# An S5 half step issued before the lag products, SiLU units spread anew, GLU halves moved one RG-LRU period earlier

### What is the reference?

```python
h = rmsnorm(x, ln_g)
u_a, z_a, u_b, z_b, g_a, g_b = split(h @ w_in)
y_a, s5_new = s5_mixer(u_a, ...)        # complex diagonal scan, 32 groups x 64 states
y_a = gelu(y_a)
y_a = y_a * sigmoid(y_a @ w_glu + b_glu)            # GLU
p_a = (y_a * silu(z_a)) @ w_pa
xc, conv_new = causal_conv(u_b, ...)    # width 4
y_b, lru_new = rglru(xc, ...)           # h = a_t * h + g_t, gates by block-diagonal products
p_b = (y_b * silu(z_b)) @ w_pb
m = sigmoid(g_a) * p_a + sigmoid(g_b) * p_b
y = rmsnorm(x + m @ w_out, final_gain)
```

### What does the change do?

Three lists are edited; no instruction is added or taken away. The product and the VectorE step of `z(0, 0)` come before `kv`. Of the 13 `zb` units, one fewer stands ahead of `y(0, 1)`, one more ahead of `z(1, 2)`, two more ahead of `y(1, 1)`. The GLU halves of periods 2, 3 and 4 go to periods 1, 2 and 3; period 1 then has one `zc` unit for two, and period 4 two for one. In period 1 VectorE does its GLU half after the second cast, in the other periods after the second tap.

```diff
-ZCS = (0, 2, 1, 1, 1, 2, 2, 2, 0)
+ZCS = (0, 1, 1, 1, 2, 2, 2, 2, 0)
 GLU_Z = {(0, 2): (0, 0), (1, 2): (1, 0)}
-GLU_REC = {2: (1, 1), 3: (0, 2), 4: (1, 2)}
+GLU_REC = {1: (1, 1), 2: (0, 2), 3: (1, 2)}
...
+    yield "z", 0, 0
     yield "kv", 0, 0
-    yield "z", 0, 0
     yield "za", 2, 0
     yield "za", 3, 0
...
     yield "z", 1, 1
-    yield from zb_at("zb", 1, 4)
+    yield from zb_at("zb", 1, 3)
     yield "y", 0, 1
-    yield from zb_at("zb", 4, 5)
+    yield from zb_at("zb", 3, 4)
     yield "z", 0, 2
-    yield from zb_at("zb", 5, 8)
+    yield from zb_at("zb", 4, 6)
     yield "glu", 0, 0
-    yield from zb_at("zb", 8, 9)
+    yield from zb_at("zb", 6, 10)
     yield "z", 1, 2
+    yield from zb_at("zb", 10, 11)
     yield "y", 1, 1
     yield "shout", 0, 1
-    yield from zb_at("zb", 9, 12)
+    yield from zb_at("zb", 11, 12)
     yield "glu", 1, 0
...
                 tap(0, 1)
-                if k in GLU_REC:
+                if k in GLU_REC and k > 1:
                     glu(*GLU_REC[k])
...
                 tap(1, 2)
                 cast(1)
+                if k == 1:
+                    glu(*GLU_REC[k])
                 tap(2, 0)
```

### What did one profiled run look like?

One profiled execution on the slowest core, in us unless ns is written; L12 is line 12 of the kernel. 1 busy time (PEld: TensorE's weight loads), 2 busy tenths in 40 slices (PEclk: granted clock), 3 DMA queues, 4 the chain that ended last, 5 costly groups with the idle time before them and its releaser, 6 DMA issues.

```text
span 616.0 us, 10440 instructions; the slowest of 8 cores (611.4 to 616.0 us)
## 1 busy us (share of the span) xinstructions
PE 528.7 (86%) x3737; PEld 334.1 (54%) x3744; DVE 451.1 (73%) x589; ACT 321.7 (52%) x409; POOL 66.8 (11%) x116
## 2 busy tenths in 40 slices
PE   0268889898929889997999999599999999999994
PEld 0245578565516556554566656256666666655442
DVE  3587983999997668998999999857444444447775
ACT  3698480464305579996999999921111010123342
POOL 4501010020000001110111202101100310000000
PEclk9999995998967999997999999789999999999998
DMA  8977382067114043021131121105712771102884
GB/s 198 293 250 132 80 158 53 1 108 143 18 17 101 12 112 52 1 35 19 18 52 18 22 39 27 17 10 121 179 26 39 107 136 49 36 1 102 296 302 154
DMA packets 26467, 54.44 MB, mean 88 GB/s; under 512 B 3792, under 2 KB 11120, under 8 KB 26416
## 3 DMA queue, kind: packets, MB, share of 16 engines
q0 software_dynamic: 10048, 17.35, 18.7%
q1 hardware_dynamic: 15792, 35.86, 18.6%
q10 hardware_dynamic: 576, 0.56, 0.3%
HBM read 57.43 MB, written 13.14 MB: 115 GB/s over the span
## 4 chain that ended last, share of the span: by engine, by line
PE 54%; DVE 25%; issue 9%; ACT 6%; DMA 4%; SPq 1%; DVEq 0%; ACTq 0%
PE slot L622 21%; PE slot L768 10%; PE slot L758 9%; PE slot L749 5%; DVE R L1232 5%; DMA ybz_w<-x_all 4%; PE slot L656 4%; DVE R L1271 3%; DVE R L1263 2%; PE slot L674 2%; DVE R L1254 2%; DVE R L1188 1%; DVE R L1189 1%; PE slot L725 1%; DVE R L1171 1%
## 5 line engine op out<-in xcount | busy, mean ns | idle before, releaser
L622 PE MATMUL slot<-hT,ring 128*128 128x352 bf16 x1536 | 253.4, 323 | 19.9 <-ACT R L932 7.8
L622 PEld LDWEIGHTS slot<-hT,ring 128*128 128x128 bf16 x1536 | 152.7, 101 | 110.7 <-issue 25.9
L939 ACT ACTIVATE R<-slot 128x704 bf16<-128x704 f32 x24 | 18.2, 757 | 118.4 <-PE slot L622 112.8
L1232 DVE SCALAR_TENSOR_TENSOR R<-slot,fvec,R 128x704 f32<-128x704 f32 (+1 forms) x72 | 68.0, 951 | 13.1 <-ACT R L895 5.0
L758 PE MATMUL slot<-ybz_w,ring 128*128 128x352 bf16 x384 | 61.2, 312 | 0.0
L656 PE MATMUL slot<-hT,ring 128*128 128x356 bf16 (+2 forms) x384 | 60.6, 311 | 0.0
L768 PE MATMUL slot<-R 128*128 128x512 bf16 (+1 forms) x266 | 58.7, 379 | 0.3
L1333 POOL DMA_DIRECT2D ring<-w_in_h x40 | 21.4, 537 | 289.8 <-PE slot L622 162.7
L1291 DVE SCALAR_TENSOR_TENSOR R<-R,slot 128x352 f32<-128x352 bf16 x48 | 22.8, 516 | 40.4 <-PE slot L749 40.4
L656 PEld LDWEIGHTS slot<-hT,ring 128*128 128x128 bf16 x384 | 37.4, 98 | 20.0 <-issue 0.3
L758 PEld LDWEIGHTS slot<-ybz_w,ring 128*128 128x128 bf16 x384 | 37.5, 98 | 19.7
(11 more groups left out here) (181 smaller groups left out, 736.5 us busy)
## 6 DMA issues: line engine op xcount, KB each, us to landing
ring<-w_in_h POOLq DMA_DIRECT2D x40, 256.0 KB, 4.4
R<-x_all SPq DMA_DIRECT2D x17, 512.0 KB, 11.8
y_all<-R SPq DMA_DIRECT2D x9, 512.0 KB, 2.7
ybz_w<-x_all SPq DMA_DIRECT2D x8, 512.0 KB, 14.2
d_u<-R SPq DMA_DIRECT2D x3, 704.0 KB, 5.3
R<-d_u SPq DMA_DIRECT2D x24, 88.0 KB, 3.0
d_y<-R SPq DMA_DIRECT2D x3, 704.0 KB, 4.4
R<-d_y SPq DMA_DIRECT2D x24, 88.0 KB, 3.0
```

Of the source, the lines that this page charges most:

```text
L622: m = e.matmul(out[:, 512 * h:512 * h + HB], lhsT=w[:, kk, :], rhs=hT[:, kk, t0:t0 + HB], start=kk == 0, stop=kk == 7)
L1232: e.scalar_tensor_tensor(out=o, in0=tap_in(("ub", k, v), v, w), scalar=cw[w], in1=o, op0=ALU.mult, op1=ALU.add).then_inc(s_cv, 1)
```

### What were the times without the change?

| what | value |
|---|---|
| time, median of 3 | 618.6 us (618.35 to 619.44) |
| the profiled execution's own time | 617.68 us |
| its span, slowest core | 616.0 us |
| TensorE matmul busy | 528.7 us (86%) |
| VectorE busy | 451.1 us (73%) |
| ScalarE busy | 321.7 us (52%) |
| `y` to DRAM (`d_y<-R`), one transfer, issue to landing | 4.4 us |
| back from DRAM (`R<-d_y`), 8 transfers per unit, each | 3.0 us |

### Did it help?

Slower: a run takes 1.0% more time than it did.

The changed kernel takes 625.4 us (median of six executions, 621.9 to 627.3) against 619.3 us before, measured beside it. The ratio is 1.010, 95% interval 1.007 to 1.013: slower by about 6 us. In a few executions the cores of one die were granted a lower clock; the medians given here keep them, the ratios leave them out.

A forecast was written before the change was run, and what follows sets the result against it. VectorE was taken to set the pace from 102 to 390 us, with TensorE mattering where either engine waits for the other. The sum was 618.6 + 0.5 - 4 + 5 = 620.1 us; predicted 620, between 613 and 626.

The forecast's parts named there:

- the first S5 half step put ahead of kv: Start of S5: kv starts some 4 us later, saves a 1.9 us product; nothing or 0.5 us lost.
- 4 us gained at the end of S5: End of S5: two SiLU units move into TensorE's 8.21 us idle time, shortening VectorE's GLU waits; 4 us gained.
- 5 us lost in the RG-LRU periods: RG-LRU periods: later last taps in period 1, less what period 4 returns; an estimated 5 us lost.
- the GLU half put ahead of a SiLU unit in the same PSUM slot of period 1: Period 1: TensorE waits for VectorE's GLU until about 237 us instead of 229; last taps 6 to 8 us later.
- The periods after it: Period 4, freed of its GLU, was to return about 2.4 us.
- a part of the second wait stays: End of S5: part of VectorE's 3.30 us wait stays, as the next GLU half needs y's 13 us DRAM round trip.
- The bound on the other side: Period 1's stall is only VectorE's existing 1.91 us idling, both GLU waits vanish: about 612.5 us; faster by over 0.2%: 0.36.

### Why the direction was right and the size was not

The kernel was forecast slower, at 620 us (1.4 us over the 618.6 before, from 613 to 626), and is slower by 6 us, at 625.4. Three terms made the sum: 0.5 us lost by the first S5 half step put ahead of kv (the small products from which the lag products start), 4 us gained at the end of S5, 5 us lost in the RG-LRU periods. Two of the three were right in mechanism and nearly in size, the first was not. The sum of +1.5 us is smaller than the error of that term, so that the direction came out right owes something to luck.

**The main cause: the GLU half put ahead of a SiLU unit in the same PSUM slot of period 1.** This was named and nearly right in size: 5 us were forecast as lost, 6 to 8 in period 1 less 2.4 returned later. With the GLU halves and the period's units put back, everything else as changed, the kernel takes 618.9 us for 625.0, so the part costs 6.1 us (5.9 between the two kernels that have the half step back behind kv, 620.3 and 614.4). TensorE's stages take turns on two slots in program order, so the SiLU unit (a projection of 16 products) cannot start before the slot of the GLU half has been read. In the trace TensorE has to wait 5.11 us until VectorE has read the GLU half from the slot, and VectorE, held up behind it, idles 8.44 us where it idled 1.91. With only the order of the two swapped in that period, on TensorE and ScalarE, and the same work in it, the time is 619.4 us: the order in the shared slot makes 5.6 us of the loss, not the added GLU work. What ScalarE's new order did in this was not run by itself. The wait has a second price, the clock. These lines are the kernel after by stretches of time (from:to and length in us, then busy us and, as x, instructions of TensorE, its weight loads, VectorE, ScalarE, GpSimd, the granted TensorE clock, DMA share, GB/s):

```profile
228.30:231.20 2.90, 2.71 (x16) 1.42 (x16) 1.98 (x3) 2.18 (x3) 0.00 (x0) 1.00 0.00 0
231.20:236.20 5.00, 0.00 (x0) 0.00 (x0) 4.90 (x6) 4.08 (x3) 0.00 (x0) 0.85 0.00 0
236.20:241.00 4.80, 4.73 (x17) 2.42 (x18) 0.72 (x1) 0.00 (x0) 0.00 (x0) 0.50 0.00 0
```

The granted clock is 1.00 ahead of the wait and 0.50 behind it, which is 1.2 of 2.4 GHz, and the SiLU unit takes 4.85 us where it took 2.55 us with the order swapped. The Trainium skill (TensorE: Matmul & The Clock Gate, section on the HAM clock gate) says that an idle TensorE is put on half its clock; the trace agrees here, 0.50 behind 5.11 us of idling. The periods after it were to return 2.4 us; they returned 1.9 against the kernel with the GLU halves put back, 0.8 against the kernel before.

**The step that failed: the first half step ahead of kv was taken as free or 0.5 us of loss.** With it put back behind kv alone the kernel takes 620.3 us for 625.0, so it costs 4.7 us. The mechanism was right as far as it went: kv needs the slot that the half step fills, so it starts later and saves the product that stood behind it. By its own terms that is 4 us less 1.9, or 2.1; why only 0.5 of it should reach VectorE was not said. What the sum left out is the clock of kv itself. The kernel before, by stretches of time:

```profile
90.00:92.00 2.00, 2.00 (x20) 2.00 (x20) 1.23 (x1) 1.77 (x2) 0.00 (x0) 1.00 1.00 314
92.00:101.60 9.60, 9.60 (x49) 9.54 (x49) 0.00 (x0) 0.00 (x0) 0.00 (x0) 0.51 0.42 98
```

And the kernel after:

```profile
91.00:94.86 3.86, 0.54 (x18) 0.44 (x17) 3.09 (x6) 1.54 (x2) 0.00 (x0) 0.98 0.61 210
94.86:108.50 13.64, 13.64 (x64) 13.64 (x65) 12.16 (x22) 0.00 (x0) 0.00 (x0) 0.50 0.27 54
```

Before, kv had its first 2 us at the full clock and took 11.8 us; after, it follows a wait, has half the clock from its first product and takes 13.8, on every one of the eight cores (before: 11.1 to 12.8). The two gate units (SiLU of branch a) behind it take 6.55 us for 6.07. In means over the eight cores, counted from the end of the transposes that come before both: kv starts 4.2 us later, as forecast, runs 2.0 us longer, and what stands between it and the lag products is 1.4 us shorter (the product of 1.9 us no longer there, less the slower gate units). So the lag products start 4.8 us later. Some 0.9 us of that were slack, since VectorE had still been busy with its first half step, and 3.9 us reach VectorE (4.3 by the time from each core's start). So the 0.5 us should have been about 4, and the clock, in kv and the gate units, is some 2.5 of the 3.4 us that were missing. No run changed the clock alone; this share is read from the traces. And VectorE's free 10 us could not help, because TensorE had to pass kv and the lag products before it could start the second half step, in either order. With kv moved behind the two gate units, which fill its wait for the slot, the kernel takes 620.0 us, about the 620.3 of the kernel with the half step put back: the loss is gone, but no more than that.

**The gain at the end of S5 was sized rightly.** 4 us were forecast; the new spread of the SiLU units by itself makes the kernel 614.4 us for 618.6, a gain of 4.2. TensorE's 8.21 us of waiting ahead of the last half step are now spent on SiLU units, which before stood between VectorE and its GLU halves, and VectorE's waits for the two halves, 3.71 and 3.30 us, are 0.24 and 0.83. That a part of the second wait stays, for the DRAM round trip of y, was also right: VectorE waits 1.25 us for it. The trip was put at about 13 us; from TensorE's last product of that y (192.0 us) to its arrival (205.3) it is 13.3.

**The bound on the other side.** About 612.5 us was to come if period 1 absorbed its stall and both GLU waits vanished (their 7.0 us off 618.6 is 611.6). The second half happened in part (614.4 us with the SiLU spread alone); the first did not, as 1.91 us of idling cannot hold a delay of 8.

### What carries over to other kernels?

When stages take turns on few PSUM slots in program order, an early stage whose slot is read late blocks every later stage in that turn: put the unit that is read at once first, and the one whose reader comes late behind it; here the swap of two stages was worth 5.6 us. Before filling an idle engine by issuing its work earlier, ask what ends the wait after that one; a gap is only moved when the next piece of work hangs on the same chain of another engine. Judge the parts of a mixed change apart: one of the three parts here was 4.2 us faster, and the other two, 4.5 and 5.9 us slower, hid it.

### What did the runs show of the hardware that was not expected?

TensorE's granted clock fell in the middle of uninterrupted work. In the kernel before it goes from 1.00 to 0.51 at about 92 us, 2 us into kv's small fp32 products (32 columns each), with TensorE busy in 9.60 of the 9.60 us that follow; until then a pair of products starts every 0.22 us, from there on every 0.43. On the eight cores this comes 1.1 to 3.0 us into kv. With the two gate units right ahead of kv it comes later, 3.5 to 4.8 us into it, but it comes. The slowest core of that kernel, by stretches of time:

```profile
97.25:100.70 3.45, 3.45 (x34) 3.45 (x32) 3.35 (x4) 0.76 (x1) 0.00 (x0) 1.00 0.68 75
100.70:107.60 6.90, 6.90 (x34) 6.90 (x33) 5.51 (x11) 0.00 (x0) 0.00 (x0) 0.51 0.00 0
```

The clock is 1.00 for the first 3.45 us of kv and 0.51 for the rest, without a gap. So a busy TensorE in the trace need not be a TensorE at full clock, and the clock's row has to be read beside it. The Trainium skill (TensorE: Matmul & The Clock Gate, section on the HAM clock gate) has the gate follow how busy TensorE is; here busy time alone did not hold the clock.

Cores of one execution can part at a single stretch. In a second trace of the changed kernel three cores ran three projection units at the start of the merge in 10.2 us behind a wait of 2.99 us; the longest of the other cores ran them in 7.3 us behind a wait of 2.79 us. Counted from their last full scan, the three ended 2.9 us later than the others. The granted clock from 393 to 430 us is 0.86 on the three and 0.91 on the five.
